# A two-layer hybrid decoder trunk: w_out's low parts and the lambda steps move within attention, ScalarE takes the first layer norm, ada tiles come by section, and the MoE's group sums leave by halves

### Which function is being tuned?

```python
c_act = jax.nn.silu(c)
for l in range(2):
    mod = (c_act @ w_ada[l] + b_ada[l])[:, None, :]             # 1024 x 6144
    sh1, sc1, g1, sh2, sc2, g2 = jnp.split(mod, 6, axis=-1)
    u = layer_norm(x) * (1.0 + sc1) + sh1                       # parameter-free norm
    (...) = split_cols(u @ w_in[l])                             # 1024 x 2920
    y_a = mla_mixer(...)           # latent attention, 4 heads
    y_b = mlstm_mixer(...)         # gated matrix memory, 4 heads
    y_c = short_conv_mixer(...)    # c_b * conv3(c_c * c_h)
    y_d = diff_attn_mixer(...)     # softmax(q1 k1) v - lambda softmax(q2 k2) v, rms norm, * (1 - lambda_init)
    mix = jnp.concatenate([y_a, y_b, y_c, y_d], axis=-1) @ w_out[l]
    x = layer_norm(DN_ALPHA * x + g1 * mix) * ln1_g[l] + ln1_b[l]
    u2 = layer_norm(x) * (1.0 + sc2) + sh2
    ffn = grouped_moe(u2, ...)     # 16 experts in 4 groups, best group, top 2 in it, SwiGLU, 256 wide
    x = layer_norm(DN_ALPHA * x + g2 * ffn) * ln2_g[l] + ln2_b[l]
```

### What was edited?

Opening: the norm of x goes from VectorE to ScalarE; the ada tiles are loaded and summed by section (all of shift, then all of scale) and the first section's columns are made by themselves; w_in's first tile is loaded behind them; the low part of w_in's second tile comes after the eviction of x. Attention: GpSimd's subtractions wait for the convolution's taps; the fourth low part of w_out goes behind the last splits of y; lambda's steps go ahead of the maps; the convolution's steps, diff_y and mLSTM's denominators change place. MoE: a group's sum leaves bank 6 when its own half is done, the scatter goes half by half, and the next layer's first high part goes ahead of the last expert's hT copy. One of the next layer's ada tiles moves from before the MoE into it.

```diff
-ADA_EARLY = 5
+ADA_EARLY = 4
-    tiles = [(0, k, m, None) for k in range(KC) for m in (0, 1)]
+    tiles = [(0, k, m, None) for m in (0, 1) for k in range(KC)]
...
             for n in range(ADA_FIRST):
-                if n == ADA_FIRST - 3:
-                    load_w(0, 0)
                 load_ada(n)
+            load_w(0, 0)
...
+                pool.wait_ge(*Y(conv_taps, 1))
                 for s in range(W_OUT_TILES - 1):
                     out_low(s)
...
+            def entry_moments(t):
+                total, less, squares = (entry_sums[:, t, i:i + 1] for i in range(3))
+                nc.scalar.activation(xn[:, t, :], x_sb[:, t, :], ACT.Copy, accum_out=total).then_inc(entry_act, 1)
+                act.wait_ge(entry_act, 3 * t + 1)
+                nc.scalar.activation(less, total, ACT.Copy, scale=-1.0 / D).then_inc(entry_act, 1)
+                act.wait_ge(entry_act, 3 * t + 2)
+                nc.scalar.activation(xn[:, t, :], x_sb[:, t, :], ACT.Square, bias=less, accum_out=squares).then_inc(entry_act, 1)
+                act.wait_ge(entry_act, 3 * t + 3)
+                nc.scalar.activation(var[:, t:t + 1], squares, ACT.Copy, scale=1.0 / D, bias=LN_EPS).then_inc(entry_var, 1)
+            def entry_normalise(t):
+                less, offset = entry_sums[:, t, 1:2], entry_sums[:, t, 3:4]
+                act.wait_ge(entry_rstd, t + 1)
+                nc.scalar.activation(offset, less, ACT.Copy, scale=rstd[:, t:t + 1]).then_inc(entry_act, 1)
+                act.wait_ge(entry_act, 3 * NT + t + 1)
+                nc.scalar.activation(xn[:, t, :], x_sb[:, t, :], ACT.Identity, bias=offset,
+                                     scale=rstd[:, t:t + 1]).then_inc(entry_ready, 1)
...
                     def group_out(g):
-                        act.wait_ge(*Y(down_done, 4 * g + 4))
                         for half in range(2):
+                            act.wait_ge(*((M.down_half, g + 1) if half == 0 else Y(down_done, 4 * g + 4)))
                             nc.scalar.activation(yg_hi[...], bank[6 + half][:, :], ACT.Copy).then_inc(M.yg_hi, 1)
...
                             group_out(e // 4 - 1)
+                        if e == N_EXP - 1:
+                            next_high(0)
                         turned_out(e)
                         if 2 * e + 4 < N_CHUNKS:
                             up_high(l, 2 * e + 4)
-                    next_high()
+                    next_high(1)
                     group_out(N_GRP - 1)
...
-            for t in range(NT):
-                entry_variance(t, 3 * t)
-            for t in range(NT):
-                dve.wait_ge(entry_rstd, t + 1)
-                normalise(t).then_inc(entry_ready, 1)
...
                     w_low(l, 0)
-                    w_low(l, 1)
...
                         low_part(t)
+                    w_low(l, 1)
...
                 dve.drain().then_inc(acc_rest, 1)
+                lambda_parts()
...
+                        if step == 3:
+                            nc.vector.sem_inc(conv_taps, 1)
...
-                def mlstm_y():
+                def mlstm_scale():
+                    dve.wait_ge(*Y(p_dve, NH))
                     link(V.tensor_scalar(rden[:], den[:], -1.0, None, ALU.mult))
                     ...
+                def mlstm_y():
                     dve.wait_ge(*Y(pv_done, NMAP))
...
                             turned_out(2 * p - 2 + i)
-                    if p == 1:
-                        lambda_parts()
-                    if p <= 4:
-                        conv_step(p)
+                        if p == NPAIR and i == 0:
+                            diff_y()
+                    for step in {0: (0,), 1: (1, 2), 2: (3,), 4: (4,)}.get(p, ()):
+                        conv_step(step)
...
                     if p == 5:
                         diff_out(1)
-                        dve.wait_ge(*Y(out_hi_ready, W_OUT_TILES * W_OUT_PIECES))
-                        V.tensor_tensor(w_lo[3]..., w_ring[3]..., w_hi[W_OUT_HIGH[3]]..., ALU.subtract).then_inc(out_lo_last, 1)
...
                         diff_variance()
+                        mlstm_scale()
                         latent_y()
-                diff_y()
-                dve.wait_ge(*Y(p_dve, NH))
                 mlstm_y()
                 for n, c0 in enumerate((0, 6, 2)):
                     ... y_lo ...
+                dve.wait_ge(*Y(out_hi_ready, W_OUT_TILES * W_OUT_PIECES))
+                V.tensor_tensor(w_lo[3]..., w_ring[3]..., w_hi[W_OUT_HIGH[3]]..., ALU.subtract).then_inc(out_lo_last, 1)
...
-                    post_norm(t, 1, lambda t, half: dve.wait_ge(*Y(moe_done, 2 * t + half + 1)), 7 + t,
+                    post_norm(t, 1, lambda t, half: dve.wait_ge(*Y(moe_done, (1, 3, 3, 4)[2 * t + half])), 7 + t,
...
             def first_columns():
+                if l == 0:
+                    pe.wait_ge(ada_free, KC)
+                    mod_col(7, 0, 0)
                 pe.wait_ge(*Y(acc_first, 1))
-                mod_col(7, 0, 0)
+                if l > 0:
+                    mod_col(7, 0, 0)
                 mod_col(7, 1, 1).then_inc(mod_cols, 1)
...
             def expert_down(...):
+                    elif halves and half == 0:
+                        mm.then_inc(M.down_half, 1)
...
             def scatter(g):
-                for t in range(NT):
-                    for half in range(2):
+                for half in range(2):
+                    for t in range(NT):
```

More of the change, by code:

```diff
@@ L146 @@
 N_CONST = K_PLAIN + NT * N_GRP
-MOE_SEMS = ("up_first silu_done h_ready h_turned ht_out yg_hi yg_lo turned_back from_act from_dve "
+MOE_SEMS = ("down_half up_first silu_done h_ready h_turned ht_out yg_hi yg_lo turned_back from_act from_dve "
             "slot_gates").split()
@@ L352, in build @@
         entry_var, entry_rstd, entry_ready = sem("entry_var"), sem("entry_rstd"), sem("entry_ready")
-        entry_chain = sem("entry_chain")
+        entry_chain, entry_act = sem("entry_chain"), sem("entry_act")
+        entry_sums = sb("entry_sums", [P, NT, 4])
         out_done = sem("out_done")
@@ L411, in build @@
         y_out_act = sem("y_out_act")
+        conv_taps = sem("conv_taps")
         y_lo_ready = sem("y_lo_ready")
@@ L441, in build @@
             "decay_ready": 4, "pt_done": 16, "pt_out": 16, "pv_done": 16, "o_read": 4, "y_ready": 3, "y_t": 3,
-            "y_out_act": 4, "y_lo_ready": 4, "out_hi_ready": W_OUT_TILES * W_OUT_PIECES, "out_lo_ready": W_OUT_TILES - 1, "out_lo_last": 1, "conv_ready": 1, "mix_done": 8, "ln1_used": 1, "logits": 2, "score_ready": 1,
+            "y_out_act": 4, "y_lo_ready": 4, "out_hi_ready": W_OUT_TILES * W_OUT_PIECES, "out_lo_ready": W_OUT_TILES - 1, "out_lo_last": 1, "conv_ready": 1, "conv_taps": 1, "mix_done": 8, "ln1_used": 1, "logits": 2, "score_ready": 1,
             "moe_done": 4, "x_done": 2, "group_ready": 1, "ranks": 1, "path_ready": 1,
@@ L633, in _ @@
             nc.scalar.activation(c_col[:], c_col[:], ACT.Silu).then_inc(c_ready, 1)
+            def entry_moments(t):
[14 more added lines that the diff above has]
+                                     scale=rstd[:, t:t + 1]).then_inc(entry_ready, 1)
+            act.wait_ge(x_in, 16)
+            for t in range(NT):
+                entry_moments(t)
+            for t in range(NT):
+                entry_normalise(t)
             act.wait_ge(acc_zero, 2)
@@ L898, in gate_out, with next_high @@
                                              ACT.Copy).then_inc(rows_g_out, 1)
-                def next_high():
+                def next_high(n):
                     if l < DEPTH - 1:
-                        high_part(l + 1, 0)
-                        high_part(l + 1, 1)
+                        high_part(l + 1, n)
                 with act.If(crowded < 1):
                     def group_out(g):
-                        act.wait_ge(*Y(down_done, 4 * g + 4))
                         for half in range(2):
+                            act.wait_ge(*((M.down_half, g + 1) if half == 0 else Y(down_done, 4 * g + 4)))
                             nc.scalar.activation(yg_hi[:, half * 512:(half + 1) * 512], bank[6 + half][:, :],
@@ L1201, in _ @@
                 rotate(qpe, qpe, NH).then_inc(qk_ready, 1)
-                ada_rest(23, ADA_REST)
-                dve.drain().then_inc(acc_rest, 1)
-                for t in range(NT):
-                    dve.wait_ge(*Y(qk_t, 3 + t))
-                    V.tensor_copy(kfT[:, :, t * P:(t + 1) * P],
-                                  bank[2 + t][0:QK, :].rearrange("p (h s) -> p h s", h=NH)).then_inc(kT_out, 1)
                 def lambda_parts():
@@ L1216, in lambda_parts @@
                     link(V.tensor_scalar(cur[:, C_DFG:C_DFG + DV], cur[:, C_DFG:C_DFG + DV], lam[:, 7:8], None, ALU.mult))
+                ada_rest(23, ADA_REST)
+                dve.drain().then_inc(acc_rest, 1)
+                lambda_parts()
+                for t in range(NT):
+                    dve.wait_ge(*Y(qk_t, 3 + t))
```

(16 more changed lines are left out.)

### What does the profiler show before the change?

The page is one execution under the profiler, slowest core; times in us unless marked ns, Lnnn a source line. Parts: engine busy times, 40 slices in busy tenths (PEclk is TensorE's granted clock), DMA queues, the critical chain, the costliest instruction groups (busy, mean ns, idle before and its releaser), DMA issues.

```text
span 783.7 us, 9636 instructions
## 1 busy us (share of the span) xinstructions
PE 672.3 (86%) x3630; PEld 537.8 (69%) x3630; DVE 578.7 (74%) x805; ACT 333.5 (43%) x521; POOL 60.8 (8%) x37
## 2 busy tenths in 40 slices
PE   1379899889679999999965999978967999999991
PEld 1379888669667666666555998866966766666650
DVE  6897886878888766666687998687588876665527
ACT  0153454631455444445324444563145444444520
POOL 3001000430100000000110000043010000000001
PEclk9568999989769999999957999998976999999996
DMA  9979984303537999999881992440262799999711
GB/s 341 381 235 313 319 318 150 147 1 109 200 124 271 370 411 376 394 362 366 287 294 47 366 376 90 164 160 0 56 216 106 273 390 400 368 350 321 258 54 56
DMA packets 81694, 192.39 MB, mean 246 GB/s; under 512 B 10980, under 2 KB 42980, under 8 KB 81636
## 3 DMA queue, kind: packets, MB, share of 16 engines
q1 hardware_dynamic: 75232, 184.73, 64.4%
q10 hardware_dynamic: 6408, 6.96, 3.0%
HBM read 190.60 MB, written 1.05 MB: 245 GB/s over the span
## 4 chain that ended last, share of the span: by engine, by line
PE 75%; DVE 13%; issue 5%; DMA 3%; ACT 3%; POOL 1%; POOLq 0%; SPq 0%; DVEq 0%; ACTq 0%
PE bank L1873 21%; PE bank L1928 13%; PE bank L1593 11%; PE bank L1591 7%; PE bank L1557 2%; PE bank L1808 2%; PE bank L1805 2%; PE bank L1804 2%; PE bank L1962 2%; DMA ada_open<-in_w_ada 1%; DVE us_rest L1465 1%; DVE arena L1324 1%; DMA w_ring<-in_w_in 1%; PE bank L1857 1%; PE bank L1745 1%
## 5 line engine op out<-in xcount | busy, mean ns | idle before, releaser
L1079 DVE TENSOR_TENSOR e_lo<-e_ring,e_hi 128x2048 fp32r<-128x2048 f32 x64 | 146.6, 2291 | 75.7 <-ACT e_hi L660 75.7
L660 ACT ACTIVATE e_hi<-e_ring 128x2048 fp32r<-128x2048 f32 x64 | 122.1, 1908 | 4.7 <-DMA e_ring<-in_w 4.7
L1928 PE MATMUL bank<-e_ring,hT 128*128 128x512 f32 x256 | 115.2, 593 | 1.1 <-ACT hT L891 1.1
L1873 PE MATMUL bank<-e_hi,us_hi 128*128 128x512 f32 x256 | 101.0, 402 | 0.0
L1873 PE MATMUL bank<-e_hi,us_lo 128*128 128x512 f32 x256 | 97.7, 391 | 0.0
L1928 PEld LDWEIGHTS bank<-e_ring,hT 128*128 128x128 f32 x256 | 48.3, 189 | 49.6 <-issue 47.5
L1593 PE MATMUL bank<-w_hi,u_hi 128*128 128x256 f32 (+2 forms) x224 | 67.3, 300 | 16.5 <-DVE u_lo L1073 15.6
L969 DVE SCALAR_TENSOR_TENSOR mod_acc<-ada_ring,c_col,mod_acc 128x1024 f32<-128x1024 f32 x59 | 73.9, 1279 | 10.2 <-DMA ada_ring<-in_w_ada 10.1
L1873 PE MATMUL bank<-e_lo,us_hi 128*128 128x512 f32 x256 | 68.5, 390 | 0.0
L1593 PE MATMUL bank<-w_lo,u_hi 128*128 128x256 f32 (+2 forms) x224 | 66.4, 296 | 0.0
L1593 PE MATMUL bank<-w_hi,u_lo 128*128 128x256 f32 (+2 forms) x224 | 66.3, 296 | 0.0
(11 more groups left out here) (274 smaller groups left out, 1373.6 us busy)
## 6 DMA issues: line engine op xcount, KB each, us to landing
e_ring<-in_w SPq DMA_DIRECT2D x128, 512.0 KB, 6.0
e_ring<-in_w SPq DMA_DIRECT2D x32, 1024.0 KB, 7.6
ada_ring<-in_w_ada SPq DMA_DIRECT2D x59, 512.0 KB, 7.8
w_ring<-in_w_in SPq DMA_DIRECT2D x20, 1024.0 KB, 7.1
ada_open<-in_w_ada SPq DMA_DIRECT2D x37, 512.0 KB, 8.4
w_ring<-in_w_out SPq DMA_DIRECT2D x8, 1024.0 KB, 5.2
w_ring<-in_w_in SPq DMA_DIRECT2D x2, 1056.0 KB, 6.2
ln_gb<-in_ln_g ACTq DMA_DIRECT2D x4, 512.0 KB, 5.4
```

The lines of the kernel that those rows point to most:

```text
L660: nc.scalar.activation(e_hi[slot][:], e_ring[E_RAW[c % len(E_RAW)]][:], ACT.Copy).then_inc(e_hi_ready, 1)
L1079: V.tensor_tensor(e_lo[slot][:], e_ring[slot][:], e_hi[E_HIGH[c % len(E_HIGH)]][:].bitcast(F32), ALU.subtract).then_inc(e_lo_ready, 1)
L1873: return pe.matmul(dst, u[:, k, cols], w[:, :, k % (KC // 2), :], start=start, stop=stop)
L1928: mm = pe.matmul(bank[banks[half]][:, :], hT[:, c * P:(c + 1) * P], w[:, c, half * 512:(half + 1) * 512], start=(start and c == 0), stop=( ...
```

### What were the times without the change?

| | |
|---|---|
| time, median of 3 runs | 786.15 us |
| the profiled execution's own time | 785.55 us |
| its span | 783.7 us |
| mean granted TensorE clock | 0.911 |
| TensorE busy | 672.3 us, 86% of the span |
| VectorE busy | 578.7 us, 74% |
| ScalarE busy | 333.5 us, 43% |
| GpSimd busy | 60.8 us, 8% |
| HBM read | 190.60 MB, 245 GB/s over the span |
| TensorE's share of the chain that ended last | 75% |
| VectorE's share of that chain | 13% |

### Faster or slower?

The edit saved 1.2% of the run time.

The changed kernel took 776.52 us, the median of four runs (774.2 to 778.52), the kernel before 785.65 in the same comparison: a ratio of 0.9883 (95% interval 0.9849 to 0.9917), by which it is 9.2 us faster. Timed a second time beside the kernel before, it took 775.36 us, ratio 0.9878 (0.9842 to 0.9914).

What follows compares the result with a forecast made beforehand. The prediction took TensorE's unchanged products to bound most of the span, with gains only where TensorE waits. 6.5 + 9.4 - 1.3 + 1.6 = 16.2 us took 786.15 to about 770 us, 8 times in 10 within 763 to 777.

Steps and rivals of the forecast that it cites:

- Opening: Kernel start up to the first w_in product: x's eviction from 34.0 and the first product at 38.5, 6.5 us saved.
- Attention: Middle of attention, both layers: VectorE operations no longer stretched or held back by GpSimd's subtractions, 4.7 us a layer, 9.4 in all.
- the fourth low part of w_out: In attention: w_lo's last subtraction, 4.66 us, holds back the mLSTM measures; moving it gains some 2.4 us a layer.
- the stretched tap pair: In attention: a conv tap pair takes 3.71 us against 0.87 while GpSimd subtracts; waiting for the taps gains 2.8 us.
- the step of y_d ahead of the last probability copy: In attention: diff_y now stands before the last probability copy, 0.5 us lost a layer.
- End of layer 0: MoE end of layer 0: ScalarE waits for the next w_in tile, last down product slips about 3 us; net 1.3 us lost.
- the overlapping halves: MoE end of layer 0: a group's sum and scatter go by halves and win back some of the 3 us slip.
- a way to slower: Strongest slower case: blocked hT copy costs 5 us at TensorE's lower clock, other gains are absorbed, 791 us; slower 0.02.
- End of layer 1: MoE end of layer 1: no next w_in tile, the 1.50 us wait before the last scatter goes, 1.6 us gained.

### Why the prediction came near, and which of its steps failed

The forecast was 770 us from 786.15, a gain of 16.2 us; measured were 9.2 us (ratio 0.9883, 0.9849 to 0.9917). The time, 776.52 us, fell into the forecast's 763 to 777 us with half a microsecond to spare, the size was overrated, and of the four terms the one for the end of layer 0 missed by three times. The gain comes mainly from attention: in the traces it takes 6.0 us less in layer 0 and 5.9 in layer 1. Its main cause is one move, VectorE's subtraction for the fourth low part of w_out, from ahead of the mLSTM measures to the end of attention: with it alone put back the kernel took 783.56 us (ratio 0.9968, 0.994 to 0.9996), so about 6.7 of the 9.2 us were gone. The opening adds 5.5 us up to the first product. Against them stand a held copy at layer 0's end and stretches at TensorE's lower clock.

**Opening, forecast 6.5 us.** The forecast said that the bytes up to w_in's second tile set the earliest start. The mechanism held: the first product moved from 45.0 to 39.5 us, 1 us later than forecast. What ended last was a step that the forecast passed over: VectorE makes w_in's first tile's low part ahead of copying the columns, and that tile now lands behind the ada tiles (30.8 us), so the columns came at 34.97 and x's eviction began at 35.2 and not at 34.0. Part of the lead is then lost. With the clock granted in full all through w_in's first seven tiles, the changed kernel took 45.3 and 46.3 us for them, and TensorE stood 2.6 and 3.6 us before one product, ScalarE 9.9 and 12.0 us for w_in tiles to land; with the old opening, at a mean clock of 0.96, two kernels took 44.1 and 44.4, and ScalarE stood 1.2 and 2.3 us for tiles. TensorE comes earlier and meets later tiles. With the opening's part alone the kernel was 3.7 us faster (ratio 0.9953, 0.993 to 0.9976).

**Attention, forecast 4.7 us a layer.** The forecast took away the stretched tap pair (3.71 against 0.87 us) and the fourth low part of w_out (4.66 us). Both were right as causes, and together they measured 5.9 to 6.0 us a layer. Their shares were not as forecast. With GpSimd's wait for the taps taken out again, attention took 1.5 and 1.7 us longer, not 2.8: that stretch was partly hidden behind other work. With the fourth low part put back into attention it took 3.7 and 4.1 us longer, not 2.4. The forecast counted half of the 4.66 us; but the mLSTM measures stand in VectorE's order behind the whole of it and behind the 2.19 us that it waits for its high part. VectorE would have stood 3.42 us of these 6.8 us anyway, so the measures slipped by 3.3 us in layer 0; what adds the rest of the 3.7 and 4.1 us is open. The forecast's 0.5 us for the step of y_d ahead of the last probability copy was not measured by itself. The Trainium skill, "GPSIMD Engine Reference", section 1, Specifications, says that GpSimd shares its SBUF interfaces with VectorE and contends with instructions of two SBUF inputs or in a two-port mode; the traces agree: 4.66 us beside GpSimd for a subtraction that takes 2.29 us alone, 2.11 against 0.23 us for a scaling of four columns, and no change for a copy out of PSUM (0.55 us). In which mode the scaling ran no trace shows.

**End of layer 0, forecast 1.3 us lost.** This step failed, though its mechanism was named: ScalarE waits for the next layer's w_in tile before it copies the last hT. The copy slipped by the 3 us that were forecast. The forecast then let the overlapping halves win 1.7 us back, and its sum put the lower clock at nothing, though it named it as a way to slower. Behind TensorE's wait of 3.60 us the granted clock fell to 0.51, and the eight down products took 5.37 us instead of 3.67. The halves won some 1.1 us: from the first of these products to the scatter's end it took 8.0 us, against 9.1 with the held copy but without the halves, and 8.2 in the kernel before. The time from the end of the scatter to the column products was 5.2 us, against 4.1 to 4.7 in the six traces without the held copy, for which the profile shows no wait. In all that is 3.85 us: the changed kernel takes 171.7 us from the layer's first down product to layer 1's first product, as does every other kernel with both the held copy and the halves (171.7 to 171.8), and the kernels without the held copy take 167.9 to 168.0. In the whole time this shows less surely. With the copy's old place restored and all else kept, the kernel took 771.7 us where the changed one took 775.36 on the same chip (ratios to before 0.9816 and 0.9878; their intervals overlap by 0.0005); timed another time it had a ratio of 0.987 (0.9828 to 0.9911), hardly below the changed kernel's 0.9883. Put into the kernel before alone, the held copy cost 8.2 us (ratio 1.0104, 1.0063 to 1.0146); in its one trace the end of layer 0 is 4.7 us longer and the next w_in stretch 1.6, and the rest is open.

**End of layer 1, forecast 1.6 us won.** It was 0.97 us. The scatter begins while the second half is still being split, but the second half's own copy and difference (0.60 and 0.69 us) still end after the down products.

**What the sum left out.** Its terms as measured, 5.5 + 11.9 - 3.85 + 0.97, make 14.5 us, near the 16.2 of the forecast; the spans differ by 10.2. That the sums lie so near is in part luck: attention gave 2.5 us more than forecast, the other three terms together 4.2 us less. The rest went where the forecast had no term. TensorE's granted clock falls to 0.50 (1.2 GHz) while it waits between the stages, and how soon it is back at 1.00 (2.4 GHz) differs: layer 0's sorting and first expert took 46.0 and 45.8 us instead of 43.5 (TensorE busy 35.2 and 34.6 us instead of 32.2), layer 1's w_in stretch 53.1 and 49.7 instead of 48.1. I first took the second for an effect of the held copy, as the first four traces with it had it so. The held copy is not the only cause: the kernel without it took 48.0 us there in one execution and 53.3 in the next, and the changed one 53.1 and 49.7. In the 53.3 us the clock came back, and fell again with TensorE busy (0.93, 0.50 and 0.67 in windows of 4 us). But it is not cleared either: five of the six traces without the held copy took 47.9 to 48.2 us, none of the five with it under 49.6. The Trainium skill, "TensorE: Matmul & The Clock Gate", section "What's actually happening", says that activity releases the clock and that the point at which it changes differs from run to run; the traces agree that it differs, and these differences were up to 5 us in one stretch. Whether the change makes such stretches likelier is open, and some of it looks so: the kernel before took the same for its three such stretches within 0.3 us in both its traces; in each of the five traces with all of attention's part one of the two sortings took 45.8 to 46.0 us, in five with the old attention or with the fourth low part put back none over 43.7; and with attention's part alone the stage shrank by 10.5 us in both layers together and the time by only 5.6 (3.8 to 7.3).

### What carries over to other kernels?

- An operation that nobody needs yet, standing in an engine's program ahead of one that a critical engine waits for, costs its own wait and its duration, less what its engine would have stood there anyway: one 2.3 us subtraction, stretched to 4.7 by a neighbour and with a 2.2 us wait in front, held the next operation back by 3.3 us, and moving it behind the attention was worth 4 us a layer.
- Before an engine is told to wait for a transfer, look what stands behind that wait in its order: the split of a tile that lands late, put ahead of one 0.4 us copy, held TensorE for 3.6 us.
- Sum the waits of a forecast, then ask of each wait that moves whether the matrix engine's clock will be back at the same point; here some 4 us of 14.5 went that way, and one trace of each kernel could not tell it from a cause.

### What did the runs show of the hardware?

- The granted clock can fall a second time while TensorE is busy throughout: 0.93, then 0.50, then 0.67 in three windows of 4 us, in one execution of a kernel that kept 1.00 there in another.
- A small VectorE operation is stretched by GpSimd as well as a large one: a scaling of 128x4 values, SBUF to SBUF, took 2.11 us while GpSimd subtracted and 0.23 us while it didn't; reductions and copies out of PSUM kept their 0.28 to 0.56 us.
- What GpSimd adds to a VectorE operation that starts beside it is about the time until GpSimd's own instruction ends. The 4.66 us subtraction of the kernel before started at 159.71 us, GpSimd's ended at 162.21, and the 2.2 us left are near the 2.29 us that it takes alone; the stretched tap pairs (0.87 us alone) ended 0.7 us behind GpSimd in both kernels that have one.
